# The experts' gather with x in two float32r parts instead of three bfloat16 parts

## What was changed

x is split into two float32r parts, X2, which lie over the staging buffer. VectorE writes the comparison twice: as float32r (SelR) for the gather, and as bfloat16 (Sel) for the transposed map and the gates as before. A gather has 2 x NT matmuls per feature block instead of 3 x NT. ScalarE's two copies for the middle part and VectorE's two subtractions for the third part are gone. Some small tables and shT move to other places.

```diff
-        X3 = [stage[:, 2048 + D * i:2048 + D * (i + 1)].bitcast(BF16).rearrange("p (t d) -> p t d", t=NT)
-              for i in range(3)]
+        X2r = sb_over("stage", 2048, "X2", 2 * NT * D, F32R)
+        X2 = [X2r[:, NT * D * i:NT * D * (i + 1)].rearrange("p (t d) -> p t d", t=NT) for i in range(2)]
+        SelR = sb_over("misc", 4608, "SelR", NT * 4 * CAP, F32R)[:, :].rearrange("p (t e s) -> p t e s", t=NT, e=4)
...
-    shT = view(stage, 6656, 2, T)
+    shT = view(XT, 0, 2, T)
...
-                xs = [x.rearrange("p t (q k) -> p t k q", k=KD) for x in X3]
+                xs = [x.rearrange("p t (q k) -> p t k q", k=KD) for x in X2]
...
-                        for i in range(3 * NT):
+                        for i in range(2 * NT):
                             mm = pe.matmul(ps[1 + at // 512][:, at % 512:at % 512 + n], xs[i // NT][:, i % NT, k, :],
-                                           Sel[:, i % NT, e0:e0 + es, :], start=(i == 0), stop=(i == 3 * NT - 1))
+                                           SelR[:, i % NT, e0:e0 + es, :], start=(i == 0), stop=(i == 2 * NT - 1))
...
-                copy(X3[0][:, 0, :], Xv[:, 0, :]).then_inc(x_hi, 1)
+                copy(X2[0][:, 0, :], Xv[:, 0, :]).then_inc(x_hi, 1)
...
-                for t in range(NT):
-                    act.wait_ge(x_rest, t + 1)
-                    copy(X3[1][:, t, :], ACCv[:, t, :]).then_inc(x_mid, 1)
...
                     dve.wait_ge(x_hi, t + 1)
-                    tt(ACCv[:, t, :], Xv[:, t, :], X3[0][:, t, :], ALU.subtract).then_inc(x_rest, 1)
+                    tt(X2[1][:, t, :], Xv[:, t, :], X2[0][:, t, :].bitcast(F32), ALU.subtract).then_inc(x_split, 1)
...
-                def third_part(t):
-                    dve.wait_ge(x_mid, t + 1)
-                    tt(X3[2][:, t, :], ACCv[:, t, :], X3[1][:, t, :], ALU.subtract).then_inc(x_split, 1)
...
-                    tt(Sel, slot, over(mine, CAP), ALU.is_equal).then_inc(S.sel_ready, 1)
+                    tt(SelR, slot, over(mine, CAP), ALU.is_equal).then_inc(S.sel_ready, 1)
+                    tt(Sel, slot, over(mine, CAP), ALU.is_equal).then_inc(S.rank_read, 1)
                     dve.tensor_copy(Gp, Gs[:, :, bass.ds(e0, 4), :]).then_inc(S.selg_ready, 1)
                     dve.wait_ge(S.sel_ready, j + 1)
+                    dve.wait_ge(S.rank_read, j + 1)
```

More of the change, by code:

```diff
@@ L79 @@
 LoopSems = namedtuple("LoopSems", '''
-    norm2_loaded rms_in rms_out sel_ready selg_ready rank_next gathered xg_act xg_dve silu_done h_done ht_tr
+    norm2_loaded rms_in rms_out sel_ready selg_ready rank_read rank_next gathered xg_act xg_dve silu_done h_done ht_tr
     ht_done st_tr st_done dn_half ys_hi ys_lo sc_done acc_done
@@ L87, in hybrid_kernel, with sb_over @@
     with ExitStack() as ctx:
+        place = {}
         def sb(name, n, dt=F32):
-            return ctx.enter_context(nc.sbuf_tensor(name, [P, n], dt))
+            tensor = ctx.enter_context(nc.sbuf_tensor(name, [P, n], dt))
+            place[name] = nc.sbuf_base - n * (2 if dt == BF16 else 4)
+            return tensor
+        def sb_over(other, at, name, n, dt):
+            return nc.alloc_sbuf_tensor_at(name, [P, n], dt, offset=place[other] + 4 * at)
         def sem(name):
@@ L107, in hybrid_kernel @@
         last_pair2 = sb("last_pair2", 1, I32)
-        before16 = sb("before16", P, BF16)[:, :]
-        ones16 = sb("ones16", P, BF16)[:, :]
-        Mk16 = sb("Mk16", NT * EXPERTS, BF16)[:, :].rearrange("p (t e) -> p t e", t=NT)
         def view(t, at, *dims):
@@ L220, in hybrid_kernel @@
         ident16 = mscr16(P)
-        X3 = [stage[:, 2048 + D * i:2048 + D * (i + 1)].bitcast(BF16).rearrange("p (t d) -> p t d", t=NT)
-              for i in range(3)]
+        X2r = sb_over("stage", 2048, "X2", 2 * NT * D, F32R)
+        X2 = [X2r[:, NT * D * i:NT * D * (i + 1)].rearrange("p (t d) -> p t d", t=NT) for i in range(2)]
+        SelR = sb_over("misc", 4608, "SelR", NT * 4 * CAP, F32R)[:, :].rearrange("p (t e s) -> p t e s", t=NT, e=4)
+        before16, ones16, Mk16 = (view(misc, 4384 + 64 * i, 64).bitcast(BF16) for i in range(3))
+        Mk16 = Mk16.rearrange("p (t e) -> p t e", t=NT)
         r0 = 512
@@ L361, in hybrid_kernel @@
         x_hi = msem("x_hi")
-        x_rest = msem("x_rest")
-        x_mid = msem("x_mid")
         x_split = msem("x_split")
@@ L1096, in _ @@
                 act.wait_ge(op_done, 4)
-                copy(X3[0][:, 0, :], Xv[:, 0, :]).then_inc(x_hi, 1)
+                copy(X2[0][:, 0, :], Xv[:, 0, :]).then_inc(x_hi, 1)
                 root(1)
                 act.wait_ge(x1_ready, 2)
-                copy(X3[0][:, 1, :], Xv[:, 1, :]).then_inc(x_hi, 1)
-                for t in range(NT):
-                    act.wait_ge(x_rest, t + 1)
-                    copy(X3[1][:, t, :], ACCv[:, t, :]).then_inc(x_mid, 1)
+                copy(X2[0][:, 1, :], Xv[:, 1, :]).then_inc(x_hi, 1)
                 xt_unit(2)
@@ L1351, in _ @@
                 dve.wait_ge(rows_loaded, 32)
-                dve.tensor_copy(before16, before)
-                link(dve.tensor_copy(ones16, ones[:, 0:P]))
                 yml, ysm, ygl = (ACCv[:, :, 256 * i:256 * (i + 1)] for i in (0, 1, 3))
@@ L1481, in _ @@
                     dve.wait_ge(x_hi, t + 1)
-                    tt(ACCv[:, t, :], Xv[:, t, :], X3[0][:, t, :], ALU.subtract).then_inc(x_rest, 1)
+                    tt(X2[1][:, t, :], Xv[:, t, :], X2[0][:, t, :].bitcast(F32), ALU.subtract).then_inc(x_split, 1)
+                dve.tensor_copy(before16, before)
+                dve.tensor_copy(ones16, ones[:, 0:P])
                 link(dve.tensor_copy(ident16, ident))
-                def third_part(t):
-                    dve.wait_ge(x_mid, t + 1)
-                    tt(X3[2][:, t, :], ACCv[:, t, :], X3[1][:, t, :], ALU.subtract).then_inc(x_split, 1)
-                third_part(0)
                 dve.wait_ge(xt_done, 8)
@@ L1492, in _ @@
                 dve.tensor_copy(XT3[:, 4:8, P:T], ps[1].rearrange("p (k t) -> p k t", k=4)).then_inc(xt_read, 1)
-                third_part(1)
                 def shared_hidden(t):
```

## The program it belongs to

```python
def moe(x, router_w, router_bias, w_gate, w_up, w_down, sh_gate, sh_up, sh_down):
    ...
    scores = jax.nn.sigmoid((xf @ router_w).astype(jnp.float32))
    ...
    _, top_e = lax.top_k(sel, TOP_K)
    g = jnp.take_along_axis(scores, top_e, axis=1)
    g = g / g.sum(-1, keepdims=True) * ROUTED_SCALE
    ...
    def body(acc, inp):
        tok, gate, e = inp
        xb = x_pad[tok]
        hb = jax.nn.silu(xb @ w_gate[e]) * (xb @ w_up[e])
        yb = (hb @ w_down[e]) * gate[:, None].astype(xb.dtype)
        return acc.at[tok].add(yb), None
    ...
    shared = (jax.nn.silu(xf @ sh_gate) * (xf @ sh_up)) @ sh_down
    return (acc[:T] + shared).reshape(B, S, D)
```

## Where the time went without the edit

| | |
|---|---|
| median of 3 runs | 1414.94 us (1413.28 to 1415.94) |
| the profiled execution | 1416.03 us, span 1414.0 us |
| TensorE busy | 1370.5 us, 97% of the span |
| VectorE, ScalarE busy | 604.5 us (43%), 284.1 us (20%) |
| gather matmuls (L803) | 1632, of 269 ns mean |
| first gather of layer 0 | 48 matmuls of 128 columns, 3.05 us from 194.44 us |
| DMA from 240 to 640 us | 401 GB/s, busy share 1.00 to 1.01 |
| granted TensorE clock in that stretch | 1.00 (2.4 GHz) |

### Its profile

The page is one execution under the profiler, slowest core; times in us unless marked ns, Lnnn a source line. Parts: engine busy times, 40 slices in busy tenths (PEclk is TensorE's granted clock), DMA queues, the critical chain, the costliest instruction groups (busy, mean ns, idle before and its releaser), DMA issues.

```text
span 1414.0 us, 20003 instructions
## 1 busy us (share of the span) xinstructions
PE 1370.5 (97%) x7186; PEld 717.0 (51%) x7186; DVE 604.5 (43%) x1374; ACT 284.1 (20%) x548; POOL 0.2 (0%) x4
## 2 busy tenths in 40 slices
PE   8999999999999999999799999999999999999995
PEld 7646444455444444554376464445544544554442
DVE  2456653334433433343544566433433443334335
ACT  3233211111111111111132332111111111111111
POOL 0000000000000000000000000000000000000000
PEclk9999999999999999999989999999999999999998
DMA  7633739999999999999436327599999999999991
GB/s 268 249 119 115 304 134 371 404 405 400 399 398 403 401 395 403 401 401 401 162 137 272 120 81 302 203 379 401 402 397 401 402 399 397 405 403 398 394 399 51
DMA packets 94724, 455.22 MB, mean 322 GB/s; under 512 B 5857, under 2 KB 6241, under 8 KB 75105
## 3 DMA queue, kind: packets, MB, share of 16 engines
q1 hardware_dynamic: 94688, 454.76, 81.7%
HBM read 453.68 MB, written 1.05 MB: 322 GB/s over the span
## 4 chain that ended last, share of the span: by engine, by line
PE 94%; DVE 4%; ACT 1%; issue 1%; DMA 0%; DVEq 0%; SPq 0%
PE ps L863 31%; PE ps L803 12%; PE ps L900 8%; PE psA L900 8%; PE psA L820 7%; PE ps L692 6%; PE ps L688 6%; PE psA L732 3%; PE ps L820 2%; PE psA L747 2%; PE psA L880 2%; PE psA L755 1%; PE psA L828 1%; PE ps L495 1%; DVE X L1206 1%
## 5 line engine op out<-in xcount | busy, mean ns | idle before, releaser
L863 PE MATMUL ps<-wbuf,misc 128*64 128x512 f32 x2048 | 450.4, 592 | 0.0
L863 PEld LDWEIGHTS ps<-wbuf,misc 128*64 128x64 f32 x2048 | 146.8, 137 | 292.9 <-issue 292.9
L1618 DVE SCALAR_TENSOR_TENSOR misc<-misc,ps 128x256 f32<-128x256 f32 x64 | 30.8, 482 | 385.8 <-ACT misc L1132 385.8
L803 PEld LDWEIGHTS ps<-misc,stage 128*128 128x128 bf16 x1632 | 168.8, 145 | 35.3 <-issue 34.7
L803 PE MATMUL ps<-misc,stage 128*128 128x256 bf16 (+1 forms) x1632 | 183.1, 269 | 0.0
L1177 DVE TENSOR_TENSOR ACC<-ACC,psA 128x512 f32<-128x512 f32 x192 | 125.6, 682 | 2.9
L900 PE MATMUL ps<-wbuf,misc 128*64 128x512 f32 x512 | 124.0, 605 | 0.0
L900 PE MATMUL psA<-wbuf,misc 128*64 128x512 f32 x512 | 120.7, 592 | 0.0
L820 PE MATMUL psA<-Y,SelT 128*128 128x512 f32 x384 | 116.4, 411 | 0.0
L692 PE MATMUL ps<-stage,XT 128*128 128x512 f32 x256 | 114.1, 600 | 0.0
L1132 ACT ACTIVATE misc<-ps 128x256 f32<-128x256 f32 x64 | 24.6, 385 | 410.9 <-PE ps L863 410.9
(11 more groups left out here) (250 smaller groups left out, 977.7 us busy)
## 6 DMA issues: line engine op xcount, KB each, us to landing
wbuf<-in_exp_w_gate SPq DMA_DIRECT2D x128, 1024.0 KB, 10.4
wbuf<-in_exp_w_up SPq DMA_DIRECT2D x128, 1024.0 KB, 15.0
wbuf<-in_exp_w_down SPq DMA_DIRECT2D x64, 2048.0 KB, 13.2
stage<-in_w_in SPq DMA_DIRECT2D x12, 2048.0 KB, 7.4
stage<-in_w_out SPq DMA_DIRECT2D x8, 1024.0 KB, 6.1
rowp<-in_rows SPq DMA_DIRECT2D x4, 1024.0 KB, 7.1
stage<-in_w_in SPq DMA_DIRECT2D x2, 1024.0 KB, 4.9
wbuf<-in_sh_w_gate SPq DMA_DIRECT2D x2, 1024.0 KB, 4.8
```

Source lines behind the costliest of these rows:

```text
L803: mm = pe.matmul(ps[1 + at // 512][:, at % 512:at % 512 + n], xs[i // NT][:, i % NT, k, :], Sel[:, i % NT, e0:e0 + es, :], start=(i == 0), ...
L863: mm = pe.matmul(ps[0][64 * e:64 * e + CAP, :], XG[:, k, CAP * (2 * b + e):CAP * (2 * b + e + 1)], wgu[b][:, e, :, k, :], start=(k == 0), ...
L1618: dve.scalar_tensor_tensor(Hh, HS, gslot, ps[0][:, F:2 * F], ALU.mult, ALU.mult)\
```

## On the chip

Run time went up by 7.1%.

The changed kernel takes 1515.19 us (median of 4 runs, 1513.96 to 1517.05) for 1414.49 us before: a ratio of 1.0713, 95% interval 1.0699 to 1.0728. It is 100.7 us slower, where a gain of 10 us was forecast.

A forecast was written before the change was run, and what follows sets the result against it. In the experts' loop TensorE and the weight DMA were taken as nearly level; a cap of about 6.5 us per layer, less the longer first gather, left about 5, 10 in all: 1404.5 us, range 1399 to 1412.

The forecast's parts named there:

- A float32r matmul of 256 columns takes 0.12 to 0.15 us: Gather in the experts' loop: pace estimated from the scatter's float32r matmuls, giving 1.9 to 2.4 us per gather for 2.65.
- slow loads of wide, strided weights: Rival in the gather: four-byte float32r weights read with a stride, 0.21 us per matmul, 1460 us; chance of slower 0.12.
- The first gather of each layer gets 0.7 to 1.7 us longer: Start of each layer: the first gather, of 128 columns, probably takes 0.7 to 1.7 us longer and starts the loads later.
- The weight loads cap the gain at about 6.5 us per layer: Experts' loop: the DMA queue never empties, so a faster TensorE waits for weights; at most about 6.5 us per layer gained.
- Off the path: VectorE's extra 0.69 us comparison per trip fits idle time; dropping ScalarE copies and VectorE subtractions in each layer saves nothing.

## Afterwards

### Why the prediction was wrong

**Main cause.** The gather's float32r weights are read from every eighth element, 32 bytes apart, and such a load holds TensorE for 0.243 to 0.249 us per matmul, while a bf16 matmul of before took 0.11 us. Storing the same two parts so that the weights lie side by side, and changing nothing else in the gather, brought the matmul to 0.12 us and the kernel from 1515.19 to 1376.28 us, below the 1414.9 us of before. It is float32r together with the old order of elements that made the whole loss. Neither does it alone: float32r in the new order is fast, and bf16 parts with the weights 32 bytes apart, the distance of the changed kernel, left the time at 1416.38 us.

**The sum of the loss.** The two gathers of a trip of the loop (four experts) took 3.98 + 3.79 = 7.77 us for 2.68 + 2.60 = 5.28, so 2.49 us more, 75 us over 30 trips. The two 128-column gathers at the start of layer 0 took 7.77 and 7.75 us for 2.89 and 3.00, and those of layer 1 much the same, so 19 us over both layers. Together that is 94 of the 100.7 us. The rest goes with TensorE's clock: behind these first gathers it was at 0.50, and the four shared down matmuls, the first gate/up block and the first down block took 4.8 us longer in layer 0 and 5.0 in layer 1. Against that, the twelve matmuls ahead of the gather took 1.45 us less in layer 0. The parts add up to 102 us, about 1 us more than was measured.

**"A float32r matmul of 256 columns takes 0.12 to 0.15 us": the step that failed, for the layout as it is.** It was scaled from the scatter, whose float32r matmuls of 512 columns took 0.255 us. But the scatter's weights lie side by side, and the estimate passed over the fact that the gather's do not. In the changed kernel such a matmul took 0.249 us, and a gather of 16 took 3.98 us where 1.9 to 2.4 had been put. For contiguous weights the estimate was right: 0.119 to 0.126 us measured. The prediction named this way out, slow loads of wide, strided weights, but held it at 0.21 us per matmul and 1460 us, with 0.12 as the chance of slower. Its mechanism was right for float32r; its size was 0.24 to 0.25 us, and it left out that the 128-column gathers would take more than double, and what the clock took behind them.

**"The first gather of each layer gets 0.7 to 1.7 us longer": wrong for the same reason.** The first gather of layer 0 took 7.77 us for 2.89, 4.9 us longer. With the weights side by side it took 3.93 us, 1.0 us longer, as had been put.

**"The weight loads cap the gain at about 6.5 us per layer": wrong in size.** It took a DMA busy share of 1.01 at 401 GB/s, and landing times of the up weights that grow from 12.7 to 18.7 us, as an engine at its limit. But four experts' weights, 12.58 MB, in a trip of 31.3 us are 402 GB/s: 401 was what TensorE asked for. With contiguous weights, a trip of 29.8 us, the same queue carried 413 GB/s. With the second part of x left out of the gather as well, it carried 414 GB/s while the gate and up matmuls waited 29.5 us for weights between 230 and 640 us: 414 GB/s was the ceiling. So a fast float32r gather brought 38.7 us instead of 10. The busy share (1.01 for 401, 1.02 for 413 and 414) could not tell the two apart. Here the gate loads could. Their median landing time hardly moved in the kernel before (windows 235:266 and 640:671), and grew with contiguous weights (235:266 and 600:631):

```profile
wbuf<-in_exp_w_gate SPq DMA_DIRECT2D x4, 1024.0 KB, 10.1
wbuf<-in_exp_w_gate SPq DMA_DIRECT2D x4, 1024.0 KB, 10.6
...
wbuf<-in_exp_w_gate SPq DMA_DIRECT2D x4, 1024.0 KB, 10.6
wbuf<-in_exp_w_gate SPq DMA_DIRECT2D x4, 1024.0 KB, 18.0
```

The up and down loads of the kernel before did land later and later, though it had no such limit; why is not known.

**Off the path, as forecast.** The second comparison on VectorE, 0.69 us per trip, and the dropped copies leave nothing that can be seen: with contiguous weights the gathers alone give 30 x (5.28 - 3.92) = 41 us less and about 3 us more at the start of the layers (in layer 0 3.93 and 3.63 us for 2.89 and 3.00), 38 together, and 38.7 were measured.

### What to carry to other kernels

Before changing the type of a stationary operand, look at the distance between its elements in bytes. Float32r weights 16 or 32 bytes apart doubled the time of the matmul (0.12 to 0.24 us and more); side by side or 8 bytes apart they did not. Where a copy makes the operand anyway, let the copy write it in the order in which the matmul reads it: here that turned 7% slower into 3% faster. And compare a DMA rate that looks like a limit with bytes per trip divided by the trip: if they agree, it may be the demand and not yet the limit.

### What the runs showed of the hardware

- **A step between 8 and 16 bytes, for float32r matmuls.** Contiguous weights: record 191 ns, 0.12 us per matmul. 8 bytes apart: 195 ns, 0.12 to 0.13 us. 16 bytes: 330 ns, 0.24 us. 32 bytes: 337 ns, 0.245 us. The Trainium skill, Advanced Engine Details and Errata, section SBUF Cachelines, has lines of 16 bytes and wants at least two hits on a line to hide its latency; the float32r runs agree with that rule, 8 bytes being the last distance tried at which two weights share a line. The Trainium skill, SBUF — State Buffer, section Door 1: The DMA port swizzle, counts a stride of 4 fp32 as free; the kernel with float32r weights 16 bytes apart, 1508.63 us, says otherwise.
- **bf16 weights did not show it.** With one weight in every 16 or every 32 bytes their record was 145 ns in both, and the first gathers, of 128 columns, ran at (197.33 - 194.44)/48 = 0.060 us per matmul in the kernel before. The two hits on a line that the Trainium skill, Advanced Engine Details and Errata, section SBUF Cachelines, asks for would by themselves have them slow; the measurement decides. Why bf16 weights escape it stays open.
- **Plain float32 transposes did not show it either.** The transposes of x load its float32 elements 32 bytes apart, with a record of 188 ns and 0.11 us per matmul of 128 columns. Other transposes of the same kernel load contiguous float32 elements (L719, 141 ns) and elements 8 bytes apart (L880, 203 ns), so a gap has a price there too, but not the step between 8 and 16 bytes:

```profile
L719 PEld LDWEIGHTS ps<-cst,ACC x24: 139/141/142, 137.0 to 854.4; 128*128 128x128 f32 x24
...
L880 PEld LDWEIGHTS psA<-cst,misc x128: 194/203/217, 209.3 to 1392.2; 128*128 128x128 f32 x128
```

- **The slow load does not follow TensorE's clock.** Its pace was 0.243 us in a gather during which the granted clock fell to 0.50 and 0.249 us in the loop at 1.00.
- **The clock fell although TensorE had no gap.** In the first 128-column gather of the changed kernel every slice shows TensorE busy with matmuls that start 0.243 us apart, yet the clock was at 0.50 in its second half; with contiguous weights, 0.12 us apart, the same gather stayed at 1.00, as this window of that variant shows:

```profile
194.00:198.00 4.00, 4.00 (x28) 2.88 (x27) 1.25 (x4) 0.60 (x1) 0.00 (x0) 1.00 0.00 0
```
